# A two-layer decoder on eight Trainium2 cores: the first layer's embedding product unsplit and moved earlier

### What is the reference?

```python
h = h + mix                                       # mix ends in "@ ev_w_out" in layer 0
h = h + _swiglu(_rmsnorm(h, norm_ffn[i]), ffn_w_gate[i], ffn_w_up[i], ffn_w_down[i])
gate = jax.nn.sigmoid(_rmsnorm(h, norm_ple[i]) @ ple_w_gate[i])
h = h + gate * (p[i] @ ple_w_proj[i])             # the "embedding product": 256 -> 1024 features
```

### Which lines change?

Chunk 16 becomes a raw chunk. The product takes 16 plain f32 matmuls of 192 columns straight from the chunk and from `ple_in`, with no split of either. It is cut in four parts of two blocks, into halves of banks 2, 3, 6 and 4: the first two stand ahead of `output_of_pair(7)`, the last two behind the output projection. ScalarE alone copies each part out. The first seven pairs of matmuls of block 3 move to just behind `output_of_pair(7)`. The order of the split places changes, and with it what chunks 18 to 21 wait for and which chunk frees three of layer 1's places (`HOME_CHUNK`).

```diff
-    return n >= N_K1 or n in (0, N_EMB[1])
+    return n >= N_K1 or n in (0, *N_EMB)
...
-    return n % HL_A if n < N_FFN[0] else (0, 3, 1, 2)[(n - N_FFN[0]) % HL]
+    return n % HL_A if n < N_FFN[0] else (1, 3, 2, 0)[(n - N_FFN[0]) % HL]
...
-HOME_CHUNK = {14: 51, 15: 51, 16: 53, 17: 54, 18: 54}
+HOME_CHUNK = {14: 51, 15: 51, 16: 52, 17: 53, 18: 53}
...
-        OUT_BANKS, EMB_BANKS = [7, 0, 6, 2, 3, 4, 5, 1], [2, 3, 7, 0, 6, 4, 5, 1]
+        OUT_BANKS, EMB_BANKS = [7, 0, 6, 4, 5, 1, 7, 0], [2, 3, 6, 4]
...
             pool.wait_ge(z_ready, NHEADS)
-            split_p()
...
-                pool.wait_ge(sum_done, KT + m + 1)
+                pool.wait_ge(e_done[0], m // 2 + 1)
...
+            def keep_embedding(q):
+                act.wait_ge(e_ready[0], q + 1)
+                act.activation(emb[:, 2 * q:2 * q + 2, :].rearrange("q m n -> q (m n)"), ps[:, EMB_BANKS[q], 0:2 * KEPT], ACT.Copy).then_inc(e_done[0], 1)
+
+            keep_embedding(0)
+            keep_embedding(1)
             keep_output(PAIRS - 1)
...
-            OUT_SPLITS = [(n, e) for n in (N_OUT[0] + HL_A, N_EMB[0], N_FFN[0], N_FFN[0] + 1) for e in range(2)]
+            OUT_SPLITS = {1: (N_EMB[0] - 1, 0), 2: (N_EMB[0] - 1, 1), 4: (N_FFN[0], 0), 5: (N_FFN[0], 1)}
...
                 if m:
                     gained(1, m - 1, x_two[:, m - 1, 0, :])
                     square(1, m - 1)
-                    n, e = OUT_SPLITS[m - 1]
+                if m in OUT_SPLITS:
+                    n, e = OUT_SPLITS[m]
                     split_hi(n, [e])
-
-            for m in range(KT):
-                act.wait_ge(e_ready[0], m + 1)
-                keep_low(EMB_BANKS[m], (sum_done, KT + m - 3) if m >= 4 else None)
-                if m == 1:
-                    gained(1, KT - 1, x_two[:, KT - 1, 0, :])
-                    square(1, KT - 1)
-                if m == 4:
-                    split_hi(N_FFN[0] + 1, [1])
+            gained(1, KT - 1, x_two[:, KT - 1, 0, :])
+            square(1, KT - 1)
+            split_hi(N_FFN[0] + 1)
+            keep_embedding(2)
+            keep_embedding(3)
             split_hi(N_FFN[0] + 2)
             act.preload_act_table_set("silu_and_others")
...
-            for m in range(KT):
-                add_low(emb[:, m, :], EMB_BANKS[m])
-                if m == 1:
-                    gained_lo(1, KT - 1, x_two)
-                if m == 4:
-                    split_lo(N_FFN[0] + 1, [1])
+            gained_lo(1, KT - 1, x_two)
+            split_lo(N_FFN[0] + 1)
             split_lo(N_FFN[0] + 2)
...
+                elif m >= 6:
+                    pe.wait_ge(sum_done, m - 5)
+                if m <= 3:
 
                     pe.wait_ge(o_lo_done, (kts[-1] + 4) % KT + 1)
...
+            def embed(q):
+
+                for m in (2 * q, 2 * q + 1):
+                    for kt in range(2):
+                        c0 = kt * DM + m * P
+                        ins = pe.matmul(ps[:, EMB_BANKS[q], (m % 2) * KEPT:(m % 2 + 1) * KEPT], w_raw[raw_slot(N_EMB[0])][:, c0:c0 + P],
+                                        ple_in[0][:, kt, :], start=kt == 0, stop=kt == 1, skip_group_check=True)
+                ins.then_inc(e_ready[0], 1)
+
+            weights(N_EMB[0])
+            pe.wait_ge(p_in[0], 16)
+            pe.wait_ge(wt_done, NHEADS - 1)
+            embed(0)
+            embed(1)
             output_of_pair(PAIRS - 1)
-
+            project_out(3, LATE[0:7])
             for m in range(KT):
-                project_out(m, LAST if m < 3 else LATE)
-
-
-            weights(N_EMB[0])
-            pe.wait_ge(pt_lo_done, 1)
-            for m in range(KT):
-
-                pe.wait_ge(sum_done, OUT_BANKS.index(EMB_BANKS[m]) + 1)
-                product_two(ps[:, EMB_BANKS[m], 0:2 * KEPT], N_EMB[0], lambda kt: kt * DM + m * P, lambda kt: p_two[:, kt, :, :],
-                            range(2)).then_inc(e_ready[0], 1)
-
+                project_out(m, LAST if m < 4 else LATE)
+            pe.wait_ge(sum_done, 3)
+            embed(2)
+            pe.wait_ge(sum_done, 4)
+            embed(3)
 
             def project_embedding():
                 weights(N_EMB[1])
                 pe.wait_ge(p_in[1], 16)
+                pe.wait_ge(e_done[0], 3)
...
-                    if c < 2:
-
-                        pe.wait_ge(sum_done, KT + 1 + max(EMB_BANKS.index((ffn_bank(c, up) + j) % 8) for j in range(2)))
-                    else:
+                    if c == 0:
+
+                        pe.wait_ge(e_done[0], 4 if up else 2)
+                    elif c >= 2:
```

More of the change, by code:

```diff
@@ L234, in hybrid_trunk @@
     sq = at("sq", [P, 4, KEPT], F32, 160)
-    p_two = at("p_two", [P, 2, 2, KEPT], F32R, 163)
     sq_sum = at("sq_sum", [P, KEPT], F32, 166)
@@ L332, in hybrid_trunk @@
             [sem(f"{n}_{i}") for i in L] for n in ("g_done", "silu_done", "gr_done", "a_done", "down_used"))
-        pt_hi_done, pt_lo_done, pg_ready = sem("pt_hi_done"), sem("pt_lo_done"), sem("pg_ready")
+        pg_ready = sem("pg_ready")
         e_ready, e_done, pg_done, sig_done, d_done = (
@@ L379, in used @@
             if n in N_EMB:
-                return (e_ready[0], KT) if n == N_EMB[0] else (e_ready[1], 1)
+                return (e_ready[0], 4) if n == N_EMB[0] else (e_ready[1], 1)
             i = 0 if n < N_K1 else 1
@@ L459, in load @@
                     sp.wait_ge(ssq_ready, 4)
-                    sp.wait_ge(sum_done, 4 * KT)
+                    sp.wait_ge(sum_done, 3 * KT)
                 elif slot == SLOT_O:
@@ L593, in add_square @@
                         ins.then_inc(sq_done, 1)
[L595 to L599, removed]
             def scale_gate(i, c):
@@ L838, in keep_ffn_low @@
                 act.activation(low[:, 2 * up:2 * up + 2, :], ps[:, k:k + 2, KEPT:2 * KEPT], ACT.Copy).then_inc((u_low if up else g_low), 1)
-            act.wait_ge(sum_done, 2 * KT)
+            act.wait_ge(h_done, KT)
             keep_ffn_low(0, 0)
@@ L882, in _ @@
                 act.wait_ge(pg_ready, m + 1)
-                keep_low(GATE_BANKS[m % 4], (sum_done, 3 * KT + m - 3) if m >= 4 else None)
+                keep_low(GATE_BANKS[m % 4], (sum_done, 2 * KT + m - 3) if m >= 4 else None)
                 if m == 0:
@@ L1261, in gate_factor @@
             def gate_factor(m):
-                dve.wait_ge(sum_done, 3 * KT + m + 1)
+                dve.wait_ge(sum_done, 2 * KT + m + 1)
                 dve.tensor_tensor(ple_t[:, m % 4, :], ple_t[:, m % 4, :], r_tok[:, :], ALU.mult).then_inc(pg_done[0], 1)
@@ L1283, in _ @@
                 dve.wait_ge(sig_done[0], m + 1)
+                dve.wait_ge(e_done[0], 4)
                 dve.wait_ge(h_done, 2 * KT + m)
@@ L1618, in project_out @@
                     pe.wait_ge(*kept(PIECES[m - 3]))
-                if m < 3:
+                elif m >= 6:
+                    pe.wait_ge(sum_done, m - 5)
+                if m <= 3:
                     pe.wait_ge(o_lo_done, (kts[-1] + 4) % KT + 1)
@@ L1721, in _ @@
                         if c == 0 and up and j == 0:
-                            pe.wait_ge(sum_done, 2 * KT)
+                            pe.wait_ge(sum_done, KT)
                             spread_factor(1)
@@ L1755, in _ @@
                 weights(N_GATE[0] + m // 2)
-                pe.wait_ge(sum_done, 3 * KT + m - 3 if m >= 4 else 2 * KT + DOWN_BANKS.index(GATE_BANKS[m]) + 1)
+                pe.wait_ge(sum_done, 2 * KT + m - 3 if m >= 4 else KT + DOWN_BANKS.index(GATE_BANKS[m]) + 1)
                 ready = (lambda kt: (x_lo_done, 2 * KT + kt + 1)) if m == 0 else None
@@ L1761, in _ @@
                 if m == 0:
-                    pe.wait_ge(sum_done, 3 * KT)
+                    pe.wait_ge(sum_done, 2 * KT)
                     square_sums(2)
@@ L1769, in _ @@
             weights(N_K1)
-            pe.wait_ge(sum_done, 4 * KT)
+            pe.wait_ge(sum_done, 3 * KT)
             for kts in (range(KT - 2), range(KT - 2, KT)):
```

### What did one profiled run look like?

The page is one execution under the profiler, slowest core; times in us unless marked ns, Lnnn a source line. Parts: engine busy times, 40 slices in busy tenths (PEclk is TensorE's granted clock), DMA queues, the critical chain, the costliest instruction groups (busy, mean ns, idle before and its releaser), DMA issues.

```text
span 522.6 us, 8978 instructions; the slowest of 8 cores (518.1 to 522.6 us)
## 1 busy us (share of the span) xinstructions
PE 495.4 (95%) x3658; PEld 431.7 (83%) x3658; DVE 284.2 (54%) x461; ACT 259.3 (50%) x461; POOL 100.0 (19%) x120
## 2 busy tenths in 40 slices
PE   2989999999999988999999999999899989999995
PEld 2878898997897888899999999999797767777354
DVE  2856625447645748588878787556662351111013
ACT  3748718534434557666665555445462352222031
POOL 1030000000000118134354543002563000111000
PEclk9999999999999999799999999999799979999998
DMA  8982540600500459998686776889259999999970
GB/s 222 337 274 84 198 126 6 237 1 0 206 38 2 161 179 309 329 280 251 206 252 211 248 235 224 260 260 297 89 179 327 343 337 348 343 339 311 333 281 21
DMA packets 18232, 113.46 MB, mean 217 GB/s; under 512 B 2432, under 2 KB 3200, under 8 KB 5264
## 3 DMA queue, kind: packets, MB, share of 16 engines
q1 hardware_dynamic: 18192, 112.89, 66.0%
HBM read 112.61 MB, written 0.28 MB: 216 GB/s over the span
## 4 chain that ended last, share of the span: by engine, by line
PE 90%; DVE 5%; issue 2%; DMA 1%; ACT 1%; SPq 0%; POOLq 0%; POOL 0%; DVEq 0%; ACTq 0%
PE ps L1597 24%; PE ps L1608 15%; PE ps L1598 11%; PE ps L1563 3%; PE ps L1516 3%; PE ps L1443 3%; PE ps L1444 3%; PE ps L1445 3%; PE ps L1454 2%; PE ps L1499 2%; PE ps L1455 2%; PE ps L1456 2%; PE ps L1585 2%; DMA x_win<-in_x 1%; PE ps L1549 1%
## 5 line engine op out<-in xcount | busy, mean ns | idle before, releaser
L994 DVE TENSOR_TENSOR w_lo<-w_raw,w_hi 128x1024 fp32r<-128x1024 f32 x106 | 143.4, 1390 | 35.2 <-ACT w_hi L669 35.2
L669 ACT ACTIVATE w_hi<-w_raw 128x1024 fp32r<-128x1024 f32 x106 | 106.5, 1050 | 29.9 <-PE ps L1598 23.7
L1597 PE MATMUL ps<-x_two,w_hi 128*128 128x384 f32 x352 | 103.5, 367 | 1.7 <-issue 1.7
L1598 PE MATMUL ps<-x_two,w_lo 128*128 128x192 f32 x352 | 89.3, 254 | 0.0
L1597 PEld LDWEIGHTS ps<-x_two,w_hi 128*128 128x128 f32 x352 | 67.7, 192 | 2.7 <-issue 2.7
L1598 PEld LDWEIGHTS ps<-x_two,w_lo 128*128 128x128 f32 x352 | 68.8, 195 | 0.0
L1608 PE MATMUL ps<-w_raw,x 128*64 128x256 f32 x416 | 50.0, 381 | 0.2 <-DVE x L1368 0.2
L1597 PE MATMUL ps<-hid_two,w_hi 128*128 128x384 f32 x176 | 50.1, 359 | 0.0
L1598 PE MATMUL ps<-hid_two,w_lo 128*128 128x192 f32 x176 | 44.1, 250 | 0.0
L607 POOL TENSOR_TENSOR g_buf<-g_buf,r_tok 128x384 f32<-128x384 f32 (+1 forms) x22 | 25.6, 1164 | 75.4 <-ACT g_buf L854 38.3
L1608 PEld LDWEIGHTS ps<-w_raw,x 128*64 128x64 f32 x416 | 28.6, 137 | 11.5 <-DVE x L1368 0.6
(11 more groups left out here) (230 smaller groups left out, 1009.7 us busy)
## 6 DMA issues: line engine op xcount, KB each, us to landing
w_raw<-in_w SPq DMA_DIRECT2D x101, 1024.0 KB, 9.6
x_win<-in_x SPq DMA_DIRECT2D x4, 512.0 KB, 10.1
f_keys<-forget_cumsum SPq DMA_DIRECT2D x8, 256.0 KB, 5.3
w_first<-in_w_first SPq DMA_DIRECT2D x2, 528.0 KB, 7.1
fox_mask_f<-in_fox_mask SPq DMA_DIRECT2D x1, 512.0 KB, 19.3
sb_mask_f<-in_sb_mask SPq DMA_DIRECT2D x1, 384.0 KB, 18.7
out<-result SPq DMA_DIRECT2D x2, 128.0 KB, 1.8
ple_in<-in_p SPq DMA_DIRECT2D x1, 192.0 KB, 14.2
```

The lines of the kernel that those rows point to most:

```text
L669: act.activation(w_hi[split_slot(n)][:, HALF_CHUNK[e]], w_raw[raw_slot(n)][:, HALF_CHUNK[e]], ACT.Copy).then_inc(w_hi_done, 1)
L994: ins = dve.tensor_tensor(w_lo[split_slot(n)][:, cs], w_raw[raw_slot(n)][:, cs], w_hi[split_slot(n)][:, cs].bitcast(F32), ALU.subtract)
L1597: pe.matmul(outp, w_hi[split_slot(n)][:, c0:c0 + P], both.rearrange("q e n -> q (e n)"), start=first and a == 0, stop=False, skip_group_ch ...
L1598: ins = pe.matmul(outp[:, 0:KEPT], w_lo[split_slot(n)][:, c0:c0 + P], both[:, 0, :], start=False, stop=last and a == len(kts) - 1, skip_gr ...
```

### How long did it take before?

| what | us |
| --- | --- |
| median of 3 runs (lowest, highest) | 526.56 (524.4, 543.54) |
| profiled execution, device time | 524.33 |
| its span on the slowest core, core 4 | 522.6 |
| spans of all cores in it | 518.1 to 522.6 |
| TensorE busy in the span | 495.4 (95%) |

### What was predicted before the run?

TensorE bounds the kernel. 5.1 us of waits, less 0.8 for f32, less 1.3 for chunk 15, plus 2.7 of clock, less 0.8 at the factor, is 4.9: 519.4 from the profiled execution; 520.5 named, range 516.5 to 526.

### What happened to the run time?

New time over old: 0.9897, so faster.

| | before | after |
| --- | --- | --- |
| median, us | 526.58 (524.4 to 543.54) | 520.05 (519.46 to 521.39) |
| profiled execution, device time | 524.33 | 519.46 |
| span of its slowest core | 522.6 (core 4) | 517.7 (core 2) |
| spans of all cores | 518.1 to 522.6 | 514.3 to 517.7 |

The ratio is 0.9897 (95% interval 0.9876 to 0.9917): faster by 1.0%, clear of the measurement's own uncertainty and inside the 2% in which the forecast put it. The medians leave disturbed runs in; the ratio leaves them out.

What follows compares the result with a forecast made beforehand.

Steps and rivals of the forecast that it cites:

- Plain f32, 5.4 for 16 matmuls: Embedding product: an f32 matmul takes 0.34, all 16 take 5.4 us against 4.6 for the 16 pairs, 0.8 more.
- First `LAST` pair 6.7 after the last `turn0`: Start of the output projection: the `LAST` pairs start at 192.1 instead of 189.50, with the last `turn0` at 185.38.
- Wait for chunk 15, 1.3: Output projection, ahead of block 6: TensorE wants chunk 15 at 197.9, its split is ready at 199.2; a new 1.3 us wait.
- The remark on the port pair: Chunk 15's split: VectorE and GpSimd share a port pair; without this rule the wait would be 0.9 and the sum 0.4 smaller.
- Gate product 3.0 earlier, without a wait: Start of the gate stage: the first gate product starts at 206.55 instead of 209.57, 3.0 us earlier, with no wait.
- The clock given back, 2.7: First gate chunk: at full clock its 16 pairs take 4.64 us instead of 7.34, so 2.7 us come back.
- The factor, 0.8: `spread_factor(1)` in the gate stage: TensorE arrives at 215.7, `diag` is ready at 216.5; a new wait of 0.8 us.
- Sum, 4.9: Whole kernel: all terms together save 4.9 us against the profiled execution, 524.33 to 519.4.
- The earlier `HOME_CHUNK` at nothing: Layer 1's loads: the earlier `HOME_CHUNK` only lets three loads be asked for earlier, at no gain.
- Spans within 2 us: Sign in the profile after: spans of the cores lie within 2 us of each other instead of 4.5.
- late x: Gate product: x's last part comes at 211.65, TensorE waits 3.0; 522.5 with clock kept (chance 0.13), 525.2 with clock lost (0.07).
- The clock falls elsewhere: Wait for chunk 15: on one of eight cores it brings a clock fall costing up to 2.7 us, 522.1; chance 0.13.

Runs made afterwards that it cites:

- The added wait on x: Kernel after the change, first gate product made to wait until all of x is split: last `turn0` to first down product 129.7 to 129.8 us on six cores, 128.1 on two.
- block 3 whole: Kernel after the change, with block 3's seven early pairs put back in its turn: last `turn0` to first down product 125.93 to 125.95 us, ratio to before 0.9888.
- the unsplit product alone: Kernel after the change, all four embedding parts behind the output projection, block 3 undivided in its turn: last `turn0` to first down product 126.31 us, ratio to before 0.9885.
- the version with three parts ahead: Kernel after the change, block 3 undivided, third embedding part right behind the last output, factor ahead of chunk 20's split: ratio to before 0.9901.

### Why was the prediction right, and where it missed?

Point by point, in its own steps:

- **Plain f32, 5.4 for 16 matmuls.** 2.72 for the first eight (186.88 to 189.60), 2.50 for the last eight (204.81 to 207.31), 5.09 for 16 in a row: 0.31 to 0.34 each. Its price was a little lower than the row of layer 1's keys.
- **First `LAST` pair 6.7 after the last `turn0`.** It came there: 190.95 and seven pairs of 0.285. The copy of the output lay under block 3's pairs.
- **Wait for chunk 15, 1.3.** 1.30 on all eight cores, ended by VectorE's split. The half behind it took 1.59, as before. The remark on the port pair has a sign wrong: a wait of 0.9 would have made the sum 0.4 larger. And its size is met only roughly: the half of before took 0.37 longer than the first, while 0.52 of GpSimd's addition was left (194.99 to 195.51).
- **Gate product 3.0 earlier, without a wait.** 3.10 earlier on core 4: 21.09 after the last `turn0`, 21.17 forecast.
- **The clock given back, 2.7.** It was, and the granted clock is 1.00, but the chunk took 4.88 for 4.64, so that only 2.5 came. Here a term was mis-sized: x was costed as just in time. Times on core 2 are 0.84 later than those of the forecast, by the last `turn0`. ScalarE's low copy of block 7 came at 205.89, which is 205.05 for 204.7, and so VectorE's last part of x ends at 209.50, when TensorE has been ready for the eighth pair for 0.1:

```profile
205.89 0.31 ACT L805 ACTIVATE low<-ps 128x192 f32<-128x192 f32 x1
209.08 0.42 DVE L996 SCALAR_TENSOR_TENSOR x_two<-h,gains,x_two 128x192 fp32r<-128x192 f32 x1 [0.31 <-ACT x_two L666]
...
209.12 0.36 PE L1589 MATMUL ps<-x_two,w_hi 128*128 128x384 f32 x1
209.32 0.25 PE L1590 MATMUL ps<-x_two,w_lo 128*128 128x192 f32 x1
209.55 0.44 PE L1589 MATMUL ps<-x_two,w_hi 128*128 128x384 f32 x1
```

  The pairs at 209.12 and 209.55 are 0.43 apart where a pair takes 0.285, and the next one is 0.08 late as well: 0.2 together. The added wait on x shows the same from the other side: on its two cores that kept their clock all of x was ready, and the chunk took 4.60. With block 3 whole and with the unsplit product alone it took 4.66 to 4.67.
- **The factor, 0.8.** The bracket is 0.77, the cost is 0.98: from the first up to the first down product it is 98.76, against 97.78 on core 6 before and with the unsplit product alone. Ahead of the factor and behind it every matmul keeps the distance that it has there, so all of the difference stands at the factor. This term was 0.2 too small, and the sentence that the split engines stand to TensorE behind the factor as they did before holds.
- **Sum, 4.9.** On core 4, whose rows the sum went by, the stretch is 4.6 shorter: 3.1 at the gate product, 2.5 of clock, less 1.0 at the factor. Apart from the short wait for x, the waits stood where they were forecast; x and the factor were each under-priced by 0.2. That the time met the forecast still closer is the luck of the later stages.
- **The earlier `HOME_CHUNK` at nothing.** Nothing speaks against it; it was not tried alone.
- **Spans within 2 us.** This sign did not come: they are 3.4 apart (514.3 to 517.7). The stretch is alike on all cores, but its start differs by 3.5 and the rest of the kernel by 2.1.

Of the rivals, late x came to 0.2 in the change and not to 3.0; the version with three parts ahead ran into it further (0.50 and 0.19). "The clock falls elsewhere" did not come in the stretch on the eight cores after, nor in the unsplit product alone with waits of 1.12 and 0.91. What the Trainium skill says under TensorE: Matmul & The Clock Gate, Part 1, that the gate's window runs free of the kernel, agrees with the wait of 2.13: the same on eight cores, a fall on six.

What the forecast saw but did not add up: the change's second half, the placing, was worth nothing; it cost 0.65 against the unsplit product alone (126.96 and 126.31). Each of its terms was there. The waits filled were 1.2 and 1.0, and behind them stood 1.3 and 0.8 as new ones. That both new waits hang on the first `LAST` pair, so that leaving block 3 where it was would have been 1.0 better, was only worked out afterwards.

### What carries over to other kernels?

Work moved into a wait on the busiest engine is won only if the event that other engines' chains start from does not move back with it: find that event first (here the first `LAST` pair), and place work behind it rather than ahead. Where another engine is as full as the busiest one, as ScalarE and VectorE are here around the factor, taking work out of that part (a split, a table load) shortened it, while moving a split to a later place in it mostly moved the wait. When the gain sought is under 1%, compare a stretch between two rows that every core has, not the time, and then look at whether the later stages keep what the stretch won: here they took more than half of 1.5 us back, with the granted clock low for longer.

### What was not expected of the hardware?

The later stages differ between executions by more than most edits here are worth: from the first down product to the end it was 203.5 to 206.4 us in all these runs for the same instructions, much of it by how long the granted clock was low near 370 and 415. And the f32 matmul of 192 columns cost 0.32 in a run of 16, 0.31 in the last eight and 0.34 in the first eight ahead of the output, with no wait shown; why is open.
